# Dilated attention's key and query panels: seven block products of 128 tokens in place of eight, two of a panel's four weight sums on GpSimd

## The edit

A panel W (1024x512) and the tokens X (1024x256) are cut into 2x2 blocks. Seven products of blocks or sums of blocks take the place of eight. Each is 2 x 4 products over 128 tokens. The four token sums are made once in a layer by VectorE (`token_sums`), of a panel's four weight sums GpSimd makes those of products 5 and 7 and VectorE those of 6 and 3 (`panel_sums`), and VectorE adds the products up in `AQ` and `AK` (`first_sum`, `product_sums`); ScalarE drains product 1 alone. A head's decay weights move ahead of the product sums in VectorE's program, the minis of a panel's first tile stand after product 5, and a row's broadcast by DMA moves from before the panels to after the first value tile.

```diff
--- before.py
+++ after.py
@@ -279,6 +279,7 @@
         x_in = [sem(f"x{tt}_in") for tt in range(NT)]
         c_in = [sem(f"c{i}_in") for i in range(2)]
         up_sums_made, gv_sums_made = sem("up_sums_made"), sem("gv_sums_made")
+        aqk_sums_made = sem("aqk_sums_made")
         mlp_sums_made = sem("mlp_sums_made")
         masks_in, first_free = sem("masks_in"), sem("first_free")
         params_in, prev_in, ranks_in = sem("params_in"), sem("prev_in"), sem("ranks_in")
@@ -466,6 +467,30 @@
         wsum = area(M["CROW"], KH, 2 * P)
         first_of = {(l, w): min(n for n, j in enumerate(half_panels()) if j[:2] == (l, w))
                     for l in range(2) for w in ("w_mlp_in", "w_mlp_out", "w1", "w2", "w_gla") if l == 0 or w != "w_gla"}
+
+        aqk_first = {l: min(n for n, j in enumerate(half_panels()) if j[:2] == (l, "w_in") and j[4] == COL_A) for l in range(DEPTH)}
+        aqk_sum = area(M["VA"] + 2048, KH, 2 * P)
+        aqk_tokens = {i: area(M["GROW"] + KH * P * j, KH, P) for j, i in enumerate((5, 6, 7, 4))}
+
+        def aqk_made(l, p, i):
+
+            return 2 * (6 * l + p) + (1 if i == 5 else 2)
+
+        def aqk_blocks(p):
+
+            x = (AQ if p < 3 else AK)[:, 4 * (p % 3):4 * (p % 3) + 4, :]
+            if p == 3:
+                return {(i, m): x[:, 2 * i - 2:2 * i, P * (m - 1):P * m] for i in (1, 2) for m in (1, 2)}
+            x = x.rearrange("p a (r s) -> p a r s", r=RES)
+            s = P // RES
+            return {(i, m): x[:, 2 * i - 2:2 * i, :, s * (m - 1):s * m] for i in (1, 2) for m in (1, 2)}
+
+        def aqk_tile(p, i):
+
+            ps = tile(f"AQ {p} {i}")[:, :2 * P]
+            if p == 3:
+                return ps.rearrange("p (a b) -> p a b", a=2)
+            return ps.rearrange("p (a s r) -> p a r s", a=2, r=RES)
 
         def quarters(n, kh=KH):
 
@@ -766,13 +791,35 @@
                                     mm(ps[:, j * 16:j * 16 + 16], m, lf[:, tt, :], start=(i == 0), stop=lastt,
                                        done="CS" if j == 3 and lastt else None)
                     release(w)
+                def aqk(p, i):
+
+                    q = quarters(aqk_first[l] + 2 * p)
+                    w, x = {1: (q[0], up_x[0]), 2: (q[1], up_x[2]), 4: (q[3], aqk_tokens[4]), 5: (aqk_sum, aqk_tokens[5]),
+                            7: (q[2], aqk_tokens[7]), 6: (q[0], aqk_tokens[6]), 3: (q[1], up_x[3])}[i]
+                    key = f"AQ {p} {i}"
+                    ps = open_tile(key)
+                    if i in (4, 5, 6, 7):
+                        pe.wait_ge(dve_done, DV.at(f"A x{i}"))
+                    if i in (5, 7):
+                        pe.wait_ge(aqk_sums_made, aqk_made(l, p, i))
+                    if i in (6, 3):
+                        pe.wait_ge(dve_done, DV.at(f"AQ {p} w{i}"))
+                    for e in range(2):
+                        for k in range(KH):
+                            mm(ps[:, e * P:e * P + P], w[:, k, e * P:e * P + P], x[:, k, :], start=(k == 0), stop=(k == KH - 1),
+                               done=key if e and k == KH - 1 else None)
+
                 for p in range(6):
                     w = panel()
-                    for n in range(2):
-                        feature_tiles(f"AQK {2 * p + n}", w, n, UT)
-                        for h, s in minis(2 * p + n):
-                            pe_mini(h, s)
+                    for i in (1, 2, 4, 5):
+                        aqk(p, i)
+                    for h, s in minis(2 * p):
+                        pe_mini(h, s)
+                    for i in (7, 6, 3):
+                        aqk(p, i)
                     release(w)
+                    for h, s in minis(2 * p + 1):
+                        pe_mini(h, s)
                 def va(j, w):
 
                     g, tt = j // 2, j % 2
@@ -787,8 +834,7 @@
                 def scores(u):
 
                     if u == 0:
-                        for n in range(6, 12):
-                            pe.wait_ge(act_done, AC.at(f"AQK {n} drained"))
+                        pe.wait_ge(dve_done, DV.at("AQ 5 c12"))
                     for tt in range(NT):
                         keys = [f"SC {2 * u + e} {tt}" for e in range(2)]
                         tiles = [open_tile(k) for k in keys]
@@ -1570,24 +1616,20 @@
                         act.dma_start(decay_rows[l].rearrange("(c p) -> p c", p=P), decay_cols,
                                       allow_slow_non_contiguous=True).then_inc(decay_out, 16)
                     if n == 4:
-                        row_to_all(stage, "g1", 0)
                         act.wait_ge(decay_out, 16 * (l + 1))
                         act.dma_start(DR.rearrange("p h s -> p (h s)"), decay_rows[l].partition_broadcast(P)).then_inc(decay_in, 16)
-                for n in range(12):
-                    x, m = (AQ, n) if n < 6 else (AK, n - 6)
-                    if n == 6 and l == 0:
+                for p in range(6):
+                    if p == 3 and l == 0:
                         act.wait_ge(dve_done, DV.at("conds"))
-                    act.wait_ge(pe_done, PE.at(f"AQK {n} full"))
-                    ps = tile(f"AQK {n}")
-                    if n in (6, 7):
-                        drain(f"AQK {n}", x[:, 2 * m:2 * m + 2, :].rearrange("p a b -> p (a b)")).then_inc(
-                            act_done, AC.drained(f"AQK {n}"))
-                    else:
-                        for e in range(2):
-                            func(in_classes(x[:, 2 * m + e, :]), by_residue(ps[:, e * T:e * T + T]), ACT.Copy).then_inc(
-                                act_done, AC.drained(f"AQK {n}" if e else None))
-                    for h, s in minis(n):
-                        act_mini(h, s)
+                    act.wait_ge(pe_done, PE.at(f"AQ {p} 1 full"))
+                    c, ps = aqk_blocks(p)[1, 2], aqk_tile(p, 1)
+                    for e in range(2):
+                        func(c[:, e], ps[:, e], ACT.Copy).then_inc(act_done, AC.drained(f"AQ {p} 1" if e else None))
+                    if p < M_HEADS:
+                        act_mini(p, 0)
+                    for h, s in minis(2 * p) + minis(2 * p + 1):
+                        if s:
+                            act_mini(h, s)
                 def va(n):
 
                     act.wait_ge(pe_done, PE.at(f"VA {n} full"))
@@ -1628,6 +1670,7 @@
                         act_done, AC.drained(f"{name} {n}"))
 
                 va(0)
+                row_to_all(stage, "g1", 0)
                 exponentials_of(0)
                 va(1)
                 va(2)
@@ -2434,20 +2477,28 @@
                 stt(x, x, ALPHA, z, ALU.mult, ALU.add).then_inc(dve_done, DV.step())
                 dve.wait_ge(dve_done, DV.count)
 
+            def decay_weights(h):
+
+                if h == 0:
+                    dve.wait_ge(act_done, AC.at("silu 7"))
+                    dve.wait_ge(decay_in, 16 * (l + 1))
+                else:
+                    dve.wait_ge(dve_done, DV.at(f"S {h - 1} drained"))
+                dve.wait_ge(dve_done, DV.count)
+                row = DR[:, h, :].rearrange("p (d s) -> p d s", d=2).unsqueeze(2).to_broadcast([P, 2, NT, T])
+                tt_(Am[:, :, :, :], row, masks[:, :, :, :], ALU.add).then_inc(dve_done, DV.step())
+                dve.wait_ge(dve_done, DV.count)
+                V.reduce_max(small[:, 0, :].rearrange("p (d t) -> p d t", d=2), Am[:, :, :, :], AX.X).then_inc(
+                    dve_done, DV.step())
+                dve.wait_ge(dve_done, DV.count)
+                tt_(small[:, 2, :].rearrange("p (d t) -> p d t", d=2), small[:, 0, :].rearrange("p (d t) -> p d t", d=2),
+                    aB[:, 1, :, :, h], ALU.add).then_inc(
+                    dve_done, DV.step())
+                ts(small[:, 1, :], small[:, 0, :], -1.0, None, ALU.mult).then_inc(dve_done, DV.step(f"negmax {h}"))
+
             def dve_mini(h, s):
 
                 if s == 0:
-                    dve.wait_ge(dve_done, DV.count)
-                    row = DR[:, h, :].rearrange("p (d s) -> p d s", d=2).unsqueeze(2).to_broadcast([P, 2, NT, T])
-                    tt_(Am[:, :, :, :], row, masks[:, :, :, :], ALU.add).then_inc(dve_done, DV.step())
-                    dve.wait_ge(dve_done, DV.count)
-                    V.reduce_max(small[:, 0, :].rearrange("p (d t) -> p d t", d=2), Am[:, :, :, :], AX.X).then_inc(
-                        dve_done, DV.step())
-                    dve.wait_ge(dve_done, DV.count)
-                    tt_(small[:, 2, :].rearrange("p (d t) -> p d t", d=2), small[:, 0, :].rearrange("p (d t) -> p d t", d=2),
-                        aB[:, 1, :, :, h], ALU.add).then_inc(
-                        dve_done, DV.step())
-                    ts(small[:, 1, :], small[:, 0, :], -1.0, None, ALU.mult).then_inc(dve_done, DV.step(f"negmax {h}"))
                     dve.wait_ge(pe_done, PE.at(f"S {h} full"))
                     ps = tile(f"S {h}")
                     dve.wait_ge(act_done, AC.at(f"exp {h}"))
```

(39 more changed lines are left out.)

## The program it belongs to

```python
def mixer(u, w_in, ...):
    z = u @ w_in                                  # (256, 1024) @ (1024, N_IN)
    qk_m, v_m, o_m, gate_m, qkv_a, gates_br = jnp.split(z, idx, axis=-1)
    y_a = mlstm_branch(qk_m, v_m, o_m, gate_m, ...) @ w_a
    y_b = dilated_attention(qkv_a, slopes) @ w_b
    return (jax.nn.sigmoid(g_a) * y_a + jax.nn.sigmoid(g_b) * y_b) @ w_out

def dilated_attention(qkv, slopes):
    # 3 patterns (dilation 1, 4, 16) x 8 slots x 64; queries and keys: 2 x 1536 columns
    ...
```

## The kernel as it stood

| | before |
| --- | --- |
| median of 3 (lowest, highest) | 2331.36 us (2330.11, 2332.87) |
| the profiled execution | 2335.75 us, span 2333.4 us |
| granted TensorE clock, share of full speed | 0.989 |
| TensorE products, busy | 2259.0 us (97%), 11638 records |
| TensorE weight loads, busy | 1830.8 us (78%) |
| VectorE, busy | 1382.0 us (59%) |
| ScalarE, busy | 491.9 us (21%) |
| GpSimd, busy | 243.8 us (10%) |
| chain that ended last | TensorE 91%, VectorE 6% of the span |

### Profiler output for the unedited kernel

The page is one execution under the profiler, slowest core; times in us unless marked ns, Lnnn a source line. Parts: engine busy times, 40 slices in busy tenths (PEclk is TensorE's granted clock), DMA queues, the critical chain, the costliest instruction groups (busy, mean ns, idle before and its releaser), DMA issues.

```text
span 2333.4 us, 29055 instructions
## 1 busy us (share of the span) xinstructions
PE 2259.0 (97%) x11638; PEld 1830.8 (78%) x11638; DVE 1382.0 (59%) x2512; ACT 491.9 (21%) x1063; POOL 243.8 (10%) x165
## 2 busy tenths in 40 slices
PE   7999999999999999999999999999999989989998
PEld 5888588799868885877998655588888877767987
DVE  4674234645756433367866677775566457666456
ACT  1212220110011223201010256321200023343200
POOL 0000001331000000013320000000000001001442
PEclk9999999999999999999999999999999989999999
DMA  9883438545575533475665411433433324345452
GB/s 393 276 311 111 149 115 311 210 156 181 191 272 181 188 136 135 170 263 196 208 216 179 168 37 37 154 109 127 151 128 123 114 91 163 127 163 178 153 185 81
DMA packets 179764, 398.70 MB, mean 171 GB/s; under 512 B 21168, under 2 KB 25648, under 8 KB 176560
## 3 DMA queue, kind: packets, MB, share of 16 engines
q1 hardware_dynamic: 136736, 285.03, 34.8%
q0 software_dynamic: 24080, 93.69, 11.4%
q10 hardware_dynamic: 18816, 18.12, 2.4%
HBM read 395.71 MB, written 1.11 MB: 170 GB/s over the span
## 4 chain that ended last, share of the span: by engine, by line
PE 91%; DVE 6%; ACT 1%; issue 1%; DMA 1%; SPq 0%; DVEq 0%; ACTq 0%
PE bank L571 89%; DVE arena L2103 3%; PE bank L569 2%; DVE arena L2109 2%; ACT arena L1431 1%; DVE arena L2106 1%; DMA arena<-in_w_ada 1%; ACT arena L1434 0%; DVE junk L2109 0%; ACT L1431 0%; DVE arena L2241 0%; DVE arena L3057 0%; SPq L3219 0%; DVE arena L2172 0%; DVE arena L2182 0%
## 5 line engine op out<-in xcount | busy, mean ns | idle before, releaser
L571 PE MATMUL bank<-arena 128*128 128x256 f32 (+5 forms) x11054 | 2191.8, 366 | 40.7 <-DVE arena L2103 17.4
L571 PEld LDWEIGHTS bank<-arena 128*128 128x128 f32 (+2 forms) x11054 | 1761.1, 190 | 455.1 <-issue 239.9
L2103 DVE TENSOR_TENSOR arena<-arena 128x1024 f32<-128x1024 f32 (+7 forms) x543 | 455.0, 853 | 223.7 <-PE bank L571 185.3
L1431 ACT ACTIVATE arena<-arena 128x512 f32<-128x512 f32 (+5 forms) x427 | 213.6, 521 | 809.5 <-DVE arena L2103 463.1
L2109 DVE SCALAR_TENSOR_TENSOR arena<-arena 128x1028 f32<-128x1028 f32 (+6 forms) x367 | 308.8, 858 | 98.8 <-DMA arena<-in_w_ada 79.8
L2103 DVE TENSOR_TENSOR arena<-arena,bank 128x256 f32<-128x256 f32 (+2 forms) x326 | 150.1, 485 | 158.5 <-PE bank L571 148.9
L3297 POOL DMA_DIRECT2D arena<-in_w_ada x88 | 62.9, 715 | 1709.7 <-DVEq L2118 1688.9
L1434 ACT ACTIVATE arena<-bank 128x512 f32<-128x512 f32 (+1 forms) x179 | 97.8, 598 | 426.6 <-PE bank L571 402.4
L2103 DVE TENSOR_TENSOR arena<-bank,arena 128x512 f32<-128x512 f32 (+2 forms) x95 | 60.4, 645 | 165.5 <-PE bank L571 148.9
L1431 ACT ACTIVATE arena<-bank 128x256 f32<-128x256 f32 (+1 forms) x121 | 50.3, 433 | 505.8 <-PE bank L571 505.2
L2109 DVE SCALAR_TENSOR_TENSOR arena<-bank,arena 128x254 f32<-128x254 f32 (+2 forms) x184 | 78.1, 469 | 73.3 <-PE bank L569 33.9
(11 more groups left out here) (37 smaller groups left out, 221.4 us busy)
## 6 DMA issues: line engine op xcount, KB each, us to landing
arena<-in_w_ada POOLq DMA_DIRECT2D x88, 1028.0 KB, 6.5
arena<-in_w_in SPq DMA_DIRECT2D x84, 1024.0 KB, 7.5
arena<-in_w SPq DMA_DIRECT2D x56, 1024.0 KB, 6.8
arena<-in_w_mlp_in SPq DMA_DIRECT2D x32, 1024.0 KB, 7.3
arena<-in_w_mlp_out SPq DMA_DIRECT2D x32, 1024.0 KB, 6.8
arena<-in_w_gla SPq DMA_DIRECT2D x12, 1024.0 KB, 7.4
arena<-in_w_ada SPq DMA_DIRECT2D x16, 514.0 KB, 19.7
arena<-in_w_a SPq DMA_DIRECT2D x8, 1024.0 KB, 6.7
```

The source lines that it names most:

```text
L571: ins = nc.tensor.matmul(out, lhsT, rhs, start=start, stop=stop)
L1431: return nc.scalar.activation(out, x, f, **kw)
L2103: return V.tensor_tensor(out, x, y, op)
```

## Timing with the edit

Change in run time: +0.57%.

The changed kernel took 2347.68 us (median of 10 runs, 2341.61 to 2350.53), the kernel before 2333.8 us beside it (10 runs, 2329.93 to 2336.3): ratio 1.0057, 95% interval 1.0047 to 1.0068. It is slower by 14 us, where 16 us less TensorE work and 3 us of stall were forecast.

A forecast was written before the change was run, and what follows sets the result against it. The prediction took TensorE to set the time in both layers' attention panels. 2331.4 us less 16.2 us of TensorE work plus 3 us of stall gave 2318 us, 8 in 10 between 2312 and 2328 us.

The forecast's parts named there:

- Removed and added work of TensorE: Both layers' attention panels: 13.86 us of products replaced by 12.5 us, gaining 1.34 us a panel, 16 us for 12.
- VectorE about 15 against 16.9 us: Period of one panel and one head: VectorE's work, with the added sums, stays below TensorE's time.
- The load before: VectorE's existing work in a period of panel and head, put at 9.2 us from 18.2 x 55.5/110.
- The weight sums and adds: VectorE's added work per panel: two weight sums of 1.31 us and seven adds of 0.42 us, 5.6 us.
- GpSimd's sums were taken as hidden: Two weight sums a panel on GpSimd, 2.4 us each, have a panel's time and hide.
- 0.5 to 2 us of stall in two or three panels: Each layer's panels with both a head's decay and normalisation: VectorE nears TensorE's time; some 3 us in all.
- The strongest other way: VectorE limits most panels, 20 us for 18.2; eight lose 14 us, the rest gains 5: 2340 us; chance of slower 0.05.

## Afterwards

### Why the prediction was wrong

**The main cause.** VectorE's in-order program, and no longer TensorE's, set the pace where it was fullest: in the two panels of each layer that carry both a head's decay weights and another head's normalisation, and at the entry to layer 0's panels. The change gave VectorE 5.5 us of sums a panel, and GpSimd's two sums beside it stretched VectorE's own work by another 2.4 us: from 9.86 us busy in a period of 18.2 us it went to 17.79 us, and with a 2.2 us wait for a root among its other waits the period became 21.1 us. With every added sum cut away and VectorE also brought earlier to layer 0, the kernel took 2317.21 us, 14.9 us below the kernel before run beside it (ratio 0.9938); with the sums in place it took 2347.68 us, 14 us above. So the change had its gain on TensorE and lost about twice as much to waits for VectorE. Some 25 of those nearly 30 us can be placed in the changed kernel's trace: the three middle periods took 8.3 us in layer 0 and 7.5 us in layer 1 more than three times the 16.84 us that one takes without the sums, and the entry to layer 0 cost 7.5 us of waits and 1.7 us of lower clock. (Distances between runs are differences of their ratios to the kernel before, timed beside each.)

**Removed and added work of TensorE: right.** A panel was to fall from 13.86 to 12.5 us and a period of panel and head from 18.2 to 16.9 us. With the sums cut away the period measured 16.84 us, without a wait: 1.36 us a panel, 16 us for twelve. The 16 us were real.

**"VectorE about 15 against 16.9 us": here it failed.** Two terms of that sum were wrong. The load before was taken as 9.2 us, an average over 110 us; a head's period has 9.86 us. The weight sums and adds, 5.6 us, were right (5.5 us). The step that broke is that GpSimd's sums were taken as hidden, because GpSimd had time for them. They cost VectorE about 2.4 us where they met its mask add: 2.85 for 1.23 us, and 0.96 for 0.16 us on a four-column add. Where they met only small operations they cost 2.0 us: 0.95 for 0.16 us, and 1.39 for 0.17 us on a scaling of two columns. The small ones ended within 0.03 us of GpSimd's sum: VectorE paid the rest of the sum that was running, however little it had to do itself. With them cut to a few elements in ten of the twelve panels, and nothing of VectorE's taken away, the kernel took 2331.97 us (ratio 1.0001), 13 us less. That is what the two sums on GpSimd cost. By the durations in the trace, two sums of 1.22 us on VectorE would have cost it as much; that was not run. The kernel before had shown the effect: the 1.31 us that the prediction took for a weight sum is the mean of 22 adds in the up projection, most of which took about 1.2 us, while two of them, beside GpSimd's sums, took 4.51 us together.

The Trainium skill, GPSIMD Engine Reference, section Specifications, says that GpSimd's SBUF interfaces are shared with VectorE, with contention against instructions in a 2-port perf mode or with two SBUF inputs. The trace agrees: the adds with both inputs in SBUF were stretched (2.85 for 1.23 us), while the reduction stayed at 1.22 us and the adds with one input in PSUM at 0.42 us. The stretched two-column scaling (1.39 for 0.17 us) has one tensor input; whether it ran in a 2-port mode no run here shows.

**"0.5 to 2 us of stall in two or three panels": the mechanism was right, its size too small.** The forecast was some 3 us in all. 9.86 + 5.5 + 2.4 us is 17.8 us, already above TensorE's 16.84 us, so what was too much became TensorE's wait: 4.5 and 1.2 us before the transposes of layer 0, 4.2 and 1.2 us in layer 1. Taking VectorE's own two weight sums out, 2.5 us a panel, gave back 16 us (2328.64 us, ratio 0.999), about as much as taking away the contention. Putting a head's root ahead of the next decay weights, which took away the 2.2 us wait and no work, gave nothing (2348.51 us, ratio 1.0068 against 1.0057): the wait moved to the bank that VectorE frees next.

**Layer 0's entry was not looked at.** The prediction read TensorE as busy without a gap there and set VectorE's slack from an average. In layer 0 TensorE begins the panels at about 136 us, while VectorE is in the convolutions and modulation products until 149.6 us, where it also stood in the kernel before (149.2 us). Before, ScalarE drained the panels and TensorE's first need of VectorE's result came late enough. Now product 6 needs a weight sum of VectorE, the third of these four operations (the first two are rows of the conditioning):

```profile
149.75 4.83 DVE L2146 TENSOR_TENSOR arena<-arena 128x1024 f32<-128x1024 f32 x4
149.96 0.75 POOL L3379 DMA_DIRECT2D arena<-in_w_ada  x1 [2.60 <-DVEq L2161]
153.39 1.95 PE L596 MATMUL bank<-arena 128*128 128x128 f32 x9 [3.86 <-DVE arena L2146]
```

And GpSimd's first sum, which product 5 needs, stood behind the load of a modulation panel, which waited for VectorE in turn:

```profile
141.77 0.70 POOL L3379 DMA_DIRECT2D arena<-in_w_ada  x1 [6.45 <-DVEq L2161]
142.56 2.36 POOL L3329 TENSOR_TENSOR arena<-arena 128x1024 f32<-128x1024 f32 x1
...
145.07 2.02 PE L596 MATMUL bank<-arena 128*128 128x128 f32 x16 [3.26 <-DVE arena L2152]
```

The last line names VectorE, but TensorE started as GpSimd's sum ended, 142.56 + 2.36 = 144.92 us. Together 7.5 us of waits with the 0.42 us between them, in layer 0 alone. It shows by itself: with all sums cut the kernel stayed at 2323.2 us (ratio 0.9969), and bringing VectorE forward by up to 8.7 us on top gave another 7 us, 2317.21 us (ratio 0.9938). In the changed kernel the same head start alone gave 7 us (2337.62 us, ratio 1.0026).

**The waits cost more than their length.** After two of them TensorE came back at a lower clock (the changed kernel, busy windows; the clock is the eighth figure, behind POOL):

```profile
150.00:153.40 3.40, 0.01 (x1) 0.04 (x1) 3.29 (x4) 0.00 (x0) 0.71 (x1) 1.00 0.55 163
153.40:156.00 2.60, 2.60 (x14) 2.60 (x15) 2.47 (x3) 0.00 (x0) 2.57 (x1) 0.57 0.51 206
156.00:160.00 4.00, 4.00 (x27) 3.84 (x27) 3.93 (x3) 0.00 (x0) 3.92 (x2) 0.86 0.00 0
194.00:197.00 3.00, 2.80 (x12) 2.16 (x13) 2.83 (x8) 0.60 (x1) 0.00 (x0) 0.62 0.49 115
```

A granted clock of 0.57 is mostly the lower of its two levels, 1.2 for 2.4 GHz. From the first two busy windows, 2.6 x 0.43 + 4 x 0.14 is 1.7 us lost behind the 3.86 us wait, and about as much behind the one of 4.51 us (3 x 0.38 + 5 x 0.11; the window 197 to 202 us had 0.89). The prediction had no such term. The length of the wait does not settle the loss: the records behind the wait at the entry, 152 in each run, took 19.68 us behind 3.86 us, 19.68 us behind 2.30 us in the run with both cuts, and 18.05 us behind 2.89 us in the run without GpSimd's sums.

The Trainium skill, TensorE: Matmul & The Clock Gate, Part 1, says that the engine is throttled by default and that activity releases it; the rows agree, with 0.57 of the full clock behind a wait of 3.86 us and 0.62 behind one of 4.51 us.

**The strongest other way** named in the prediction, VectorE as the limit in most panels, 20 us for each of eight and 2340 us in all, came true in kind and for fewer panels: 21.1 and 20.1 us in the two periods of layer 0 that carry both a head's decay and another's normalisation, 20.7 and 19.7 us in layer 1, while the next ones took 17.6 us. It was priced well for those four, and given too small a chance. That its 2340 us lies as near the measured 2347.68 us is in part luck, since it lacks layer 0's entry and counts four panels too many.

### What to carry to other kernels

When work is moved off the limiting engine, draw up one period of the engine that takes it, instruction by instruction with its waits, and also the moment at which that engine arrives at the first period: an average over a stage hides both. Work on GpSimd is not free because GpSimd is idle; look whether it runs beside instructions of VectorE that read two tensors from SBUF, and add the stretch to VectorE's sum, up to the length of a whole GpSimd instruction for each (here 2.19 us for an operation of 0.17 us). If the sum then comes within a few per cent of the engine relieved, expect the other side of the break-even.

### What was not expected of the hardware

- Contention was mutual and reached the smallest operation: a four-column add took 0.95 us for 0.16 us beside a GpSimd sum, a scaling of two columns up to 2.19 for 0.17 us, and GpSimd's sum up to 3.37 for 2.36 us.
- Waits of 3.86 and 4.51 us each left TensorE below its full clock in the following 8 us (0.57 and 0.86, 0.62 and 0.89), some 1.7 us more each. So did a wait of 2.30 us in the run with every sum cut and VectorE brought earlier (0.73 and 0.76 in the next 6.7 us). Behind the wait of 3.26 us the clock stayed at 1.00, whereas in the run with the two steps exchanged it was 0.65 right behind a gap with a wait of 3.28 us in it.
- A wait may be given to the wrong engine: the one of 3.26 us was named VectorE's, and ended with GpSimd's sum.
